# Weights loaded one head earlier, rope steps on GpSimd, and sums of squares on ScalarE, in a hybrid encoder layer

## The chip, the cores and the metric

The kernel runs on all eight cores of one Trainium2 chip, four cores to a die. Each core takes one of two sequences and a quarter of its 8192 positions as queries; it computes keys and values for the whole sequence itself, so that the cores exchange nothing. The metric is device microseconds of the slowest core. A core has five instruction queues that run independently: PE (TensorE matmul), DVE (VectorE), ACT (ScalarE), POOL (GpSimd) and SP (SyncE, here only for issuing DMAs). Each queue runs in order, and an instruction waits on semaphores of the others.

## The reference

One layer of an encoder. Two token mixers read the same normed input through one projection; mixer B is the attention that the change is next to.

```python
z = rms_norm(x, norm1_g) @ w_in
u, v, c_q, c_kv, k_rope, gate_logits = jnp.split(z, cuts, axis=-1)
# mixer A
u = gelu(u);  v = layer_norm(gelu(v), v_ln_g, v_ln_b)
y_a = (u * (w_s applied to chunks of 128 positions of v, + b_s)) @ w_a_o
# mixer B, 8 heads
cos, sin = rope_tables(positions)
q = rms_norm(rms_norm(c_q) @ w_uq);  q = [q_nope, rope(q_rope)]
k_nope, v = split(rms_norm(c_kv) @ w_ukv)
k = rms_norm([k_nope, k_rope]);      k = [k_nope, rope(k_rope)]
y_b = softmax(q k^T / sqrt(192)) v @ w_b_o       # all 8192 keys
# merge, then the channel mixer
x = x + (sigmoid(gate_A) * y_a + sigmoid(gate_B) * y_b) @ w_out
up = conv3(rms_norm(x) @ w_up) + conv_b;  val, gate = split(up)
x = x + (silu(gate) * val) @ w_down
```

The norm of a key head is taken over 192 numbers: 128 from `k_nope` of that head and 64 from the shared `k_rope`. The kernel needs only the sum of their squares for each key and head; it is applied later, as the scale of the exponential.

## The kernel before

All activations lie feature by position, with 128 features on the partitions. The kernel goes through phases with a barrier between them, and inside a phase the work is written as generators, of which two run interleaved (`interleave`, L389): each `yield` hands over to the other tile. The order in which the generators add instructions is the order of each engine's queue. A small scheduler (`Sched.add`, L95) derives the waits: every instruction names the resources that it reads and writes, and waits for the last writer and, when it writes, for the readers. Waits on an instruction of the same engine are left out for PE only (L140). PSUM banks are exclusive: reading one counts as writing it.

- **Stage A1** (phase 1, `gen_a1`, L468): 16 tiles of 512 positions. For every other tile `rope_tables` (L349) first builds the cosine and sine of 1024 positions: five DVE operations and three on ACT, and the position DMA before them. Then `gen_norm1` (L433): six squares on POOL and two on ACT (L438 to L441), a matmul with ones, Ln and Exp on ACT, eight scalings on DVE. Then the matmuls for c_kv and k_rope, the norm of c_kv (kept as `kvnT`) and the rotated `RT`. Last, for each of four blocks of 128 keys, `tk` (L510) computes `k_nope` of all eight heads into two PSUM banks, ACT squares the 1024 numbers (L518), DVE reduces them to eight sums (L520) and adds the square sum of k_rope (L522) into `ssqk`, one resource for both tiles.
- **Stage A2a** (phase 2, `gen_a2a`, L550): the same norm for the core's own queries.
- **Stage A2b** (L577 to L614): `wload` puts six DMAs of `wuq` into POOL's queue. All of them write one resource, so that each waits for the one before. Then `rope_tables` runs five times on one set of scratch tiles, and 40 units of `gen_a2b` (8 heads, 5 query tiles) compute the queries. All five tables share the resource `R_tq`, which `gen_a2b` reads.
- **Attention** (phase 3, L665 to L711): for each head 64 key blocks per query tile. The keys and values of the next head are built from `kvnT` and `wkv` by `gen_kv` (L649) during the last query tile of a head (L705); head 7 is the last, and nothing is built in it.
- **Phase 4** (L722 on): after a barrier, eight DMAs of `wC`, the weights of u and v, go into POOL's queue (L730), again one resource; behind them `gen_norm1` runs over the core's five tiles of input. Then u and v with their gating, the merge (`gen_mg`), and from phase 5 the output projection and the MLP.

Memory is one large tensor, handed out first-fit by `Mem` with tags that are freed together (L191 to L227). `wload` (L310) issues its DMAs from POOL.

Of the kernel before, what the change touches and what calls it, by code (L numbers as in the profile page):

```python
# [7 lines left out]
F32 = mybir.dt.float32  # L8
# [8 lines left out]
S = 8192  # L17
# [3 lines left out]
H = 8  # L21
# [224 lines left out]
def build(stop_after=None, dbg=None):  # L246
# [44 lines left out]
    def dve(fn, r=(), w=()):  # L291
        return sch.add("dve", fn, r, w)
# [4 lines left out]
    def dma(eng, out, in_, r=(), w=(), is_out=False, **kw):  # L297
        return sch.add(eng, lambda e: e.dma_start(out=out, in_=in_, **kw), r, w, dma=True, out=is_out)  # L298
# [8 lines left out]
            return inst  # L307
        return pe(fn, r, w)

    def wload(dst3, src, k, res):  # L310
        n = src.shape[1]
        step = 2048
        for c0 in range(0, n, step):
            c1 = min(n, c0 + step)
            for kk in range(k):
                dma("pool", dst3[:, kk, c0:c1], src[kk * 128:(kk + 1) * 128, c0:c1], w=[res], max_dma_last_dim=8192)

    def tap(name, ap, res):
        if dbg and name in dbg_out:
# [6 lines left out]
    def col(name, j=0, rows=128):  # L326
        o, w_ = COLS[name]
        return cols[0:rows, o + j:o + j + 1]
# [5 lines left out]
    R_gqk = Res("gqk")  # L334
    dve(lambda e: e.tensor_tensor(out=gqk, in0=col("qhg_n"), in1=col("khg_n"), op=ALU.mult), r=[R_cols], w=[R_gqk])

    wkv = mem.alloc(2 * 2048, BF16, "kv").rearrange("p (k n) -> p k n", k=2)
    R_wkv = Res("wkv")
    wload(wkv, wkv_d, 2, R_wkv)

    kvnT = mem.alloc(2 * S, BF16, "kv").rearrange("p (k n) -> p k n", k=2)
    R_kvn = [Res("kvn%d" % t) for t in range(16)]
    RT = mem.alloc(S, BF16, "kv")
    R_RT = [Res("RT%d" % t) for t in range(16)]
    rstdk = mem.alloc(512, F32, "kv")
    R_rstdk = Res("rstdk")
    R_Q = [[Res("Q%d_%d" % (h, j)) for j in range(5)] for h in range(H)]

    def rope_tables(pos_d, c0, n, cos_t, sin_t, scr, R_t, R_scr):  # L349
        pi_ = scr["pi"][:, 0:n]  # L350
        ang = scr["ang"][:, 0:n]
        ki = scr["ki"][:, 0:n]
        r1 = scr["r1"][:, 0:n]
        dma("sp", pi_, pos_d[0:1, c0:c0 + n].partition_broadcast(128), w=[R_scr])
        dve(lambda e: e.tensor_scalar(out=ang, in0=pi_, scalar1=col("invf"), scalar2=None, op0=ALU.mult), r=[R_cols, R_scr], w=[R_scr])
        dve(lambda e: e.tensor_scalar(out=ki, in0=ang, scalar1=1.0 / TWO_PI, scalar2=None, op0=ALU.mult), r=[R_scr], w=[R_scr])
        dve(lambda e: e.scalar_tensor_tensor(out=r1, in0=ki, scalar=-C1, in1=ang, op0=ALU.mult, op1=ALU.add), r=[R_scr], w=[R_scr])
        dve(lambda e: e.scalar_tensor_tensor(out=ang, in0=ki, scalar=-C2, in1=r1, op0=ALU.mult, op1=ALU.add), r=[R_scr], w=[R_scr])
        dve(lambda e: e.tensor_scalar(out=r1, in0=ang, scalar1=PI_SAFE, scalar2=-PI_SAFE, op0=ALU.min, op1=ALU.max), r=[R_scr], w=[R_scr])
        act(lambda e: e.activation(out=sin_t, in_=r1, func=AF.Sin, scale=col("sgn")), r=[R_scr, R_cols], w=[R_t])  # L360
        act(lambda e: e.activation(out=ang, in_=r1, func=AF.Sin, scale=0.5), r=[R_scr], w=[R_scr])
        act(lambda e: e.activation(out=ang, in_=ang, func=AF.Square), r=[R_scr], w=[R_scr])
        dve(lambda e: e.tensor_scalar(out=cos_t, in0=ang, scalar1=-2.0, scalar2=1.0, op0=ALU.mult, op1=ALU.add), r=[R_scr], w=[R_t])

    def rstd_from_ssq(ps_ap, n_feat, lnv, out_ap, r, w_ln, w_out):
        act(lambda e: e.activation(out=lnv, in_=ps_ap, func=AF.Ln, scale=1.0 / n_feat, bias=epsc), r=list(r) + [R_eps], w=[w_ln])
# [101 lines left out]
    def gen_a1(t):  # L468
# [37 lines left out]
        for j in range(4):  # L506
            kt = t * 4 + j
            kk = slice(kt * 128, (kt + 1) * 128)

            def tk(e, kk=kk):  # L510
                inst = None
                for half in range(2):
                    for c in range(2):
                        inst = e.matmul(PB[b1 + half], lhsT=kvnT[:, c, kk], rhs=wkv[:, c, half * 512:(half + 1) * 512], start=(c == 0), stop=(c == 1))
                return inst
            pe(tk, r=[R_kvn[t], R_wkv], w=[PR[b1], PR[b2]])
            yield
            AC(o.sqK, psum[:, b1 * 512:(b1 + 2) * 512], AF.Square, r=[PR[b1], PR[b2]], w=[o.R_sqK])  # L518
            yield
            sch.add("dve", (lambda e, o_=ssqk[:, kt * 8:(kt + 1) * 8], i_=o.sqK.rearrange("p (a b) -> p a b", a=8): e.tensor_reduce(out=o_, in_=i_, axis=AX.X, op=ALU.add)),  # L520
                    r=[o.R_sqK], w=[R_ssqk])
            TS("dve", ssqk[:, kt * 8:(kt + 1) * 8], ssqk[:, kt * 8:(kt + 1) * 8], PB[b0][:, j:j + 1], None, ALU.add, None, r=[PR[b0], R_ssqk], w=[R_ssqk])  # L522
            yield

# [141 lines left out]
        gen_kv(0, g)  # L666
    qorder = [4, 0, 1, 2, 3]
    heads = range(H) if stop_after != "B1" else range(1)
    for h in heads:
        for qi, j in enumerate(qorder):  # L670
            d0, n, _ = QTILES[j]
            cs = slice(d0, d0 + n)
# [48 lines left out]

    sch.phase = 4  # L722
    sch.barrier()
    mem.free("Q", "B", "kv")
    XT = [(0, 512), (512, 512), (1024, 512), (1536, 512), (2048, 256)]
    xnq = mem.alloc(8 * NXQ, BF16, "xnq").rearrange("p (k n) -> p k n", k=8)
    R_xnq = [Res("xnq%d" % i) for i in range(5)]
    wCb = mem.alloc(8 * 2052, BF16, "wC")[:, 0:8 * 2048].rearrange("p (k n) -> p k n", k=8)
    R_wC = Res("wC")
    wload(wCb, wC_d[:, 0:2048], 8, R_wC)  # L730
    SLc = make_slots("c", [[0, 1, 2, 3], [4, 5, 6, 7]])

    def gen_xnq(i):
# [433 lines left out]
```

How the kernel before makes its waits and increments, by code:

```python
            def body(e, ops=ops, outs=outs):  # L177
                for op in ops:
                    for d in op.deps:
                        e.wait_ge(d.sig[0], d.sig[1])
                    inst = op.fn(e)
                    if op.sig is not None:
                        inst.then_inc(op.sig[0], 16 if op.dma else 1)
                for o in outs:
                    e.wait_ge(o.sig[0], o.sig[1])
```

## Time and profile before

| | us |
|---|---|
| median of 3 runs | 4332.82 (4330.3 to 4349.22) |
| profiled execution | 4336.19 |
| its span, slowest core | 4334.6 |

| stretch of the profiled span | us |
|---|---|
| weight loads and A1 | 0 to 575 |
| A2a | 575 to 677 |
| A2b | 677 to 895 |
| attention, 8 heads | 895 to 2829 |
| norm of phase 4 | 2829 to 2954 |
| u, v, gating | 2954 to 3270 |
| merge, output projection | 3270 to 3680 |
| MLP | 3680 to 4335 |

Over the span PE is busy 3232.5 us (75%), DVE 2410.9 (56%), ACT 2051.2 (47%) and POOL 470.8 (11%). The profile is one execution on the slowest core. A line such as L374 or L387 is that of a helper through which many instructions pass (TT, STT, TS and AC at L373 to L387, `mm` at L306, `dma` at L298), so an instruction is told by its shape and its place in time as well. "[0.66 <-DVE big L520]" after an instruction says how long its engine had been idle before it and what ended that; "issue" is idle time for which the profile shows no cause.

### The profile page before, as it was taken

What the parts mean: (1) busy time and instruction counts of PE and PEld (TensorE: products, weight loads), DVE (VectorE), ACT (ScalarE), POOL (GpSimd) and SP (SyncE); (2) the same over time, 40 slices, a digit from 0 to 9 for tenths busy, and PEclk for the clock granted to TensorE, in tenths of its full rate; (3) what the DMA queues carried; (4) which work ended last, traced back from release to release, by engine and by line L of the source; (5) the groups of instructions that cost most, each with busy time, mean ns of one, the idle gap of its engine ahead of it and who ended that gap; (6) DMA issues with size and microseconds to landing.
All of it is one profiled execution on the core that took longest, in us unless ns stands there. A gap on an engine that the chain in (4) does not pass through costs nothing.

```text
span 4334.6 us, 60739 instructions; the slowest of 8 cores (4312.5 to 4334.6 us)
## 1 busy us (share of the span) xinstructions
PE 3232.5 (75%) x16679; PEld 1462.9 (34%) x16679; DVE 2410.9 (56%) x3725; ACT 2051.2 (47%) x3374; POOL 470.8 (11%) x456
## 2 busy tenths in 40 slices
PE   2455444689898989989998989915665995778778
PEld 0112111244434344444434344302222442333333
DVE  2555544767777776767777786713221114562662
ACT  1343323577776768777776768701110111230330
POOL 1212221200000000000000000022332311000000
PEclk9677677989898999989898999956767997899999
DMA  4122121000000000000000000040004321444343
GB/s 107 57 83 83 48 78 32 1 2 1 2 1 2 1 1 1 1 1 1 2 1 1 1 1 1 1 116 22 0 1 46 35 57 39 63 63 90 51 69 66
DMA packets 127658, 133.27 MB, mean 31 GB/s; under 512 B 38240, under 2 KB 85472, under 8 KB 127328
## 3 DMA queue, kind: packets, MB, share of 16 engines
q0 software_dynamic: 88176, 54.80, 9.7%
q1 hardware_dynamic: 39152, 74.58, 5.7%
q8 instruction: 145, 2.38, 0.2%
q14 instruction: 185, 1.52, 0.1%
HBM read 175.76 MB, written 8.39 MB: 42 GB/s over the span
## 4 chain that ended last, share of the span: by engine, by line
PE 58%; DVE 18%; ACT 7%; issue 6%; DMA 5%; POOL 5%; DVEq 1%; ACTq 0%; POOLq 0%; SPq 0%
PE psum L306 40%; PE psum L692 11%; POOL big L374 5%; DVE big L378 3%; PE psum L696 3%; DVE big L710 2%; ACT big L387 2%; DVE big L1040 2%; DVE big L1038 2%; DVE big L520 2%; PE psum L794 2%; DVE psum L374 1%; DMA big<-wC 1%; PE psum L659 1%; ACT big L1036 1%
## 5 line engine op out<-in xcount | busy, mean ns | idle before, releaser
L306 PE MATMUL psum<-big 128*128 128x512 bf16 (+1 forms) x11479 | 2676.8, 356 | 775.7 <-POOL big L374 375.1
L306 PEld LDWEIGHTS psum<-big 128*128 128x128 bf16 x11479 | 1032.7, 102 | 2019.4 <-issue 1083.0
L689 ACT ACTIVATE big<-psum,big 128x512 bf16<-128x512 f32 (+1 forms) x2560 | 1466.7, 602 | 503.1 <-PE psum L306 455.8
L374 DVE TENSOR_TENSOR psum<-big,psum 128x512 f32<-128x512 bf16 (+1 forms) x1880 | 1108.2, 589 | 422.5 <-ACT big L689 292.9
L692 PE MATMUL psum<-big 128*128 128x512 bf16 (+1 forms) x2560 | 868.9, 342 | 131.5 <-DVE big L711 61.0
L387 ACT ACTIVATE big<-psum 128x512 bf16<-128x512 f32 (+5 forms) x345 | 221.7, 645 | 665.2 <-PE psum L306 470.9
L374 POOL TENSOR_TENSOR big<-big 128x512 bf16<-128x512 f32 (+5 forms) x326 | 374.4, 1153 | 994.1 <-DVE big L378 307.4
L692 PEld LDWEIGHTS psum<-big 128*128 128x128 bf16 x2560 | 256.3, 100 | 431.2 <-issue 189.4
L378 DVE SCALAR_TENSOR_TENSOR big<-big,psum 128x512 bf16<-128x512 f32 (+2 forms) x248 | 173.5, 704 | 351.0 <-ACT psum L387 327.3
L374 DVE TENSOR_TENSOR big<-psum,big 128x512 f32<-128x512 f32 (+3 forms) x156 | 91.4, 596 | 363.4 <-ACT big L387 155.1
L387 ACT ACTIVATE big<-big 128x512 bf16<-128x512 f32 (+4 forms) x135 | 78.0, 579 | 380.5 <-POOL big L374 307.8
L298 POOL DMA_DIRECT2D big<-wC x24 | 18.3, 761 | 2090.5 <-DVE big L711 1978.4
L696 PE MATMUL psum<-big 128*128 128x512 bf16 (+1 forms) x640 | 219.3, 343 | 0.0
L1036 ACT ACTIVATE big<-psum,big 128x1024 f32<-128x1024 f32 x88 | 103.4, 1202 | 196.5 <-PE psum L306 136.7
L378 DVE SCALAR_TENSOR_TENSOR big<-psum,big 128x512 f32<-128x512 f32 (+3 forms) x199 | 128.7, 675 | 104.2 <-ACT big L387 101.2
L1038 DVE SCALAR_TENSOR_TENSOR big<-psum,big 128x1023 f32<-128x1023 f32 x88 | 112.5, 1279 | 85.7 <-ACT big L1036 68.8
L1048 ACT ACTIVATE big<-big 128x1024 f32<-128x1024 f32 x44 | 46.5, 1057 | 221.8 <-DVE big L1046 221.8
L710 DVE RECIPROCAL big<-psum 128x512 f32<-128x512 f32 (+1 forms) x40 | 108.8, 2721 | 54.4 <-PE psum L709 44.0
L821 PE MATMUL psum<-big 128*128 128x128 bf16 x144 | 40.9, 284 | 111.1 <-POOL big L374 111.1
L1040 DVE SCALAR_TENSOR_TENSOR big<-psum,big 128x1023 f32<-128x1023 f32 x88 | 112.9, 1283 | 9.2
L652 DVE CAST big<-psum 128x512 bf16<-128x512 f32 x128 | 88.6, 692 | 30.7 <-PE psum L306 29.9
L1062 DVE TENSOR_TENSOR big<-psum,big 128x512 f32<-128x512 f32 x32 | 22.1, 692 | 137.3 <-PE psum L306 137.3
(66 smaller groups left out, 1252.5 us busy)
## 6 DMA issues: line engine op xcount, KB each, us to landing
big<-xkv SPq DMA_DIRECT2D x16, 2048.0 KB, 20.4
big<-xq SPq DMA_DIRECT2D x12, 2048.0 KB, 11.0
big<-wup POOLq DMA_DIRECT2D x44, 512.0 KB, 6.8
big<-wdn POOLq DMA_DIRECT2D x16, 704.0 KB, 9.8
out<-big SPq DMA_DIRECT2D x32, 256.0 KB, 4.5
big<-posk SPq DMA_DIRECT2D x8, 512.0 KB, 3.7
big<-wC POOLq DMA_DIRECT2D x8, 512.0 KB, 5.2
big<-wC POOLq DMA_DIRECT2D x16, 256.0 KB, 4.5
```

Source lines behind the costliest of these rows:

```text
L306: inst = e.matmul(out, lhsT=l, rhs=rh, start=(i == 0), stop=(i == n - 1))
L374: return sch.add(eng, lambda e: e.tensor_tensor(out=out, in0=in0, in1=in1, op=op), r, w)
L378: return sch.add("dve", lambda e: e.scalar_tensor_tensor(out=out, in0=in0, scalar=scalar, in1=in1, op0=op0, op1=op1), r, w)
L387: return sch.add("act", lambda e: e.activation(out=out, in_=in_, func=func, **kw), r, w)
L652: dve(lambda e: e.tensor_copy(out=KT[:, gs], in_=PB[6]), r=[PR[6]], w=[R_KT[g]])
L689: act(lambda e, sb=sb, pb=pb, kt=kt, n=n, h=h: e.activation(out=Pb[pb][:, 0:n], in_=PB[sb][:, 0:n], func=AF.Exp, scale=rstdk[:, kt * 8 + h ...
L692: pe(lambda e, ks=ks, pb=pb, kt=kt, ob=ob, n=n: e.matmul(PB[ob][:, 0:n], lhsT=VV[:, ks], rhs=Pb[pb][:, 0:n], start=(kt == 0), stop=(kt == ...
L696: pe(lambda e, pb=pb, kt=kt, n=n: e.matmul(PB[5][:, 0:n], lhsT=ones, rhs=Pb[pb][:, 0:n], start=(kt == 0), stop=False), r=[R_ones, R_P[pb]] ...
L710: dve(lambda e, n=n: e.reciprocal(out=rinv[:, 0:n], in_=PB[5][:, 0:n]), r=[PR[5]], w=[R_rinv])
L1036: sch.add("act", (lambda e, o=a, i=up, sc=col("cw1", cc), bi=col("cb", cc): e.activation(out=o, in_=i, func=AF.Identity, scale=sc, bias=bi ...
L1038: sch.add("dve", (lambda e, o=a[:, 1:1024], i0=up[:, 0:1023], sc=col("cw0", cc), i1=a[:, 1:1024]: e.scalar_tensor_tensor(out=o, in0=i0, sc ...
L1040: sch.add("dve", (lambda e, o=a[:, 0:1023], i0=up[:, 1:1024], sc=col("cw2", cc), i1=a[:, 0:1023]: e.scalar_tensor_tensor(out=o, in0=i0, sc ...
```

## The change

Three edits. The eight loads of `wC` are issued at the start of the last head's loop, into the memory of `wkv` and `kvnT`, which gets a tag of its own (`kv1`) and is freed there; the loads name the resources of both as written. In `rope_tables`, the first operation, the clamp and the cosine go from DVE to POOL; the two range-reduction steps and the index stay on DVE. In stage A1, the square of 1024 numbers becomes eight squares of 128, each with an accumulated output that is the sum for one head; the DVE reduce is gone, and the eight squares name `ssqk` as written too.

```diff
-    def wload(dst3, src, k, res):
+    def wload(dst3, src, k, res, extra_w=()):
...
-                dma("pool", dst3[:, kk, c0:c1], src[kk * 128:(kk + 1) * 128, c0:c1], w=[res], max_dma_last_dim=8192)
+                dma("pool", dst3[:, kk, c0:c1], src[kk * 128:(kk + 1) * 128, c0:c1], w=[res] + list(extra_w), max_dma_last_dim=8192)
...
-    wkv = mem.alloc(2 * 2048, BF16, "kv").rearrange("p (k n) -> p k n", k=2)
+    wkv = mem.alloc(2 * 2048, BF16, "kv1").rearrange("p (k n) -> p k n", k=2)
...
-    kvnT = mem.alloc(2 * S, BF16, "kv").rearrange("p (k n) -> p k n", k=2)
+    kvnT = mem.alloc(2 * S, BF16, "kv1").rearrange("p (k n) -> p k n", k=2)
...
-        dve(lambda e: e.tensor_scalar(out=ang, in0=pi_, scalar1=col("invf"), scalar2=None, op0=ALU.mult), r=[R_cols, R_scr], w=[R_scr])
+        pool(lambda e: e.tensor_scalar(out=ang, in0=pi_, scalar1=col("invf"), scalar2=None, op0=ALU.mult), r=[R_cols, R_scr], w=[R_scr])
         dve(lambda e: e.tensor_scalar(out=ki, in0=ang, scalar1=1.0 / TWO_PI, scalar2=None, op0=ALU.mult), r=[R_scr], w=[R_scr])
         dve(lambda e: e.scalar_tensor_tensor(out=r1, in0=ki, scalar=-C1, in1=ang, op0=ALU.mult, op1=ALU.add), r=[R_scr], w=[R_scr])
         dve(lambda e: e.scalar_tensor_tensor(out=ang, in0=ki, scalar=-C2, in1=r1, op0=ALU.mult, op1=ALU.add), r=[R_scr], w=[R_scr])
-        dve(lambda e: e.tensor_scalar(out=r1, in0=ang, scalar1=PI_SAFE, scalar2=-PI_SAFE, op0=ALU.min, op1=ALU.max), r=[R_scr], w=[R_scr])
+        pool(lambda e: e.tensor_scalar(out=r1, in0=ang, scalar1=PI_SAFE, scalar2=-PI_SAFE, op0=ALU.min, op1=ALU.max), r=[R_scr], w=[R_scr])
         act(lambda e: e.activation(out=sin_t, in_=r1, func=AF.Sin, scale=col("sgn")), r=[R_scr, R_cols], w=[R_t])
         act(lambda e: e.activation(out=ang, in_=r1, func=AF.Sin, scale=0.5), r=[R_scr], w=[R_scr])
         act(lambda e: e.activation(out=ang, in_=ang, func=AF.Square), r=[R_scr], w=[R_scr])
-        dve(lambda e: e.tensor_scalar(out=cos_t, in0=ang, scalar1=-2.0, scalar2=1.0, op0=ALU.mult, op1=ALU.add), r=[R_scr], w=[R_t])
+        pool(lambda e: e.tensor_scalar(out=cos_t, in0=ang, scalar1=-2.0, scalar2=1.0, op0=ALU.mult, op1=ALU.add), r=[R_scr], w=[R_t])
...
-            AC(o.sqK, psum[:, b1 * 512:(b1 + 2) * 512], AF.Square, r=[PR[b1], PR[b2]], w=[o.R_sqK])
+            for hh in range(8):
+                AC(o.sqK[:, hh * 128:(hh + 1) * 128], psum[:, b1 * 512 + hh * 128:b1 * 512 + (hh + 1) * 128], AF.Square,
+                   r=[PR[b1], PR[b2]], w=[o.R_sqK, R_ssqk], accum_out=ssqk[:, kt * 8 + hh:kt * 8 + hh + 1])
             yield
-            sch.add("dve", (lambda e, o_=ssqk[:, kt * 8:(kt + 1) * 8], i_=o.sqK.rearrange("p (a b) -> p a b", a=8): e.tensor_reduce(out=o_, in_=i_, axis=AX.X, op=ALU.add)),
-                    r=[o.R_sqK], w=[R_ssqk])
             TS("dve", ssqk[:, kt * 8:(kt + 1) * 8], ssqk[:, kt * 8:(kt + 1) * 8], PB[b0][:, j:j + 1], None, ALU.add, None, r=[PR[b0], R_ssqk], w=[R_ssqk])
...
+    wC_pref = False
     for h in heads:
+        if h == H - 1 and stop_after is None:
+            mem.free("kv1")
+            wCb = mem.alloc(8 * 2052, BF16, "wC")[:, 0:8 * 2048].rearrange("p (k n) -> p k n", k=8)
+            R_wC = Res("wC")
+            wload(wCb, wC_d[:, 0:2048], 8, R_wC, extra_w=R_kvn + [R_wkv])
+            wC_pref = True
...
-    mem.free("Q", "B", "kv")
+    mem.free("Q", "B", "kv2")
+    if not wC_pref:
+        mem.free("kv1")
...
-    wCb = mem.alloc(8 * 2052, BF16, "wC")[:, 0:8 * 2048].rearrange("p (k n) -> p k n", k=8)
-    R_wC = Res("wC")
-    wload(wCb, wC_d[:, 0:2048], 8, R_wC)
+    if not wC_pref:
+        wCb = mem.alloc(8 * 2052, BF16, "wC")[:, 0:8 * 2048].rearrange("p (k n) -> p k n", k=8)
+        R_wC = Res("wC")
+        wload(wCb, wC_d[:, 0:2048], 8, R_wC)
```

`RT` and `rstdk` get the tag `kv2` in the same way.

## Rows read from the trace of the kernel before

**Rows 1.** Busy time by stretch: PE, PEld, DVE, ACT, POOL, clock, DMA, GB/s.

```profile
192.00:257.00 65.00, 32.05 (x124) 11.79 (x124) 34.42 (x46) 25.66 (x32) 14.96 (x14) 0.74 0.25 73
895.00:2829.00 1934.00, 1750.95 (x9328) 822.60 (x9327) 1411.99 (x2222) 1454.02 (x2502) 0.00 (x0) 0.92 0.00 1
```

**Rows 2.** Timeline, tail of one A1 pair: start, us, engine, line, operation, [idle before].

```profile
233.99 2.12 ACT L387 ACTIVATE big<-psum 128x1024 bf16<-128x1024 f32 x2 [2.75 <-PE psum L514]
...
235.12 1.22 DVE L520 TENSOR_REDUCE big<-big 128x8 f32<-128x1024 bf16 x1 [0.64 <-ACT big L387]
...
239.00 2.22 POOL L374 TENSOR_TENSOR big<-big 128x512 bf16<-128x512 f32 x2 [3.10 <-DMA big<-xkv]
...
248.38 0.24 DVE L383 TENSOR_SCALAR big<-big,psum 128x8 f32<-128x8 f32 x1
248.52 0.75 DVE L355 TENSOR_SCALAR big<-big 128x1024 f32<-128x1024 int32 x1
...
252.85 0.69 DVE L359 TENSOR_SCALAR big<-big 128x1024 f32<-128x1024 f32 x1
...
254.91 1.15 ACT L360 ACTIVATE big<-big 128x1024 f32<-128x1024 f32 x1
256.15 1.06 ACT L361 ACTIVATE big<-big 128x1024 f32<-128x1024 f32 x1
257.30 1.06 ACT L362 ACTIVATE big<-big 128x1024 f32<-128x1024 f32 x1
258.26 0.61 ACT L387 ACTIVATE big<-big 128x512 bf16<-128x512 f32 x1
```

**Rows 3.** Groups by shape, whole span: line, form, count, busy us, mean ns, idle.

```profile
L387 ACT ACTIVATE big<-psum 128x512 bf16<-128x512 f32 x124 | 73.9, 597 | 145.8 <-PE psum L306 141.6
...
L387 ACT ACTIVATE big<-psum 128x1024 bf16<-128x1024 f32 x64 | 65.4, 1024 | 55.1 <-DVE big L520 31.3 <-PE psum L514 22.4 <-DVE big L383 0.9
...
L374 POOL TENSOR_TENSOR big<-big 128x1024 f32<-128x1024 f32 x18 | 42.2, 2347 | 1.0 <-DVE big L384 0.2
...
L358 DVE SCALAR_TENSOR_TENSOR big<-big 128x1024 f32<-128x1024 int32 x8 | 9.8, 1225 | 0.9
...
L387 ACT ACTIVATION_READ_ACCUMULATOR big<-psum 128x1 f32 x18 | 3.5, 194 | 0.0
```

**Rows 4.** Timeline, V blocks: an activation with accumulated output and its consumer.

```profile
2975.07 1.02 ACT L387 ACTIVATE big<-psum 128x1024 f32<-128x1024 f32 x1 [2.86 <-PE psum L794]
2975.99 0.19 ACT L387 ACTIVATION_READ_ACCUMULATOR big<-psum 128x1 f32 x1
2976.29 1.23 DVE L379 SCALAR_TENSOR_TENSOR big<-big 128x1024 bf16<-128x1024 f32 x1 [22.30 <-ACT big L387]
```

**Rows 5.** Timeline, start of A1: the first squares on POOL.

```profile
62.14 2.23 POOL L374 TENSOR_TENSOR big<-big 128x512 bf16<-128x512 f32 x2
```

**Rows 6.** Timeline, query tables and the load of `wuq`.

```profile
682.17 0.49 DVE L355 TENSOR_SCALAR big<-big 128x512 f32<-128x512 int32 x1 [5.12 <-DMA big<-posq]
...
705.49 0.53 POOL L298 DMA_DIRECT2D big<-wuq  x1 [4.02 <-DMA big<-wuq]
...
723.97 0.17 DVE L363 TENSOR_SCALAR big<-big 128x2 f32<-128x2 f32 x1 [1.08 <-ACT big L362]
```

**Rows 7.** Timeline, the norm's start in A2a (first two) and in phase 4.

```profile
575.19 0.99 SPq L298 DMA_DIRECT2D big<-xq  x2
...
607.06 5.00 DVE L378 SCALAR_TENSOR_TENSOR big<-big,psum 128x512 bf16<-128x512 f32 x6 [34.52 <-ACT psum L387]
...
2829.50 105.56 SPq L298 DMA_DIRECT2D big<-xq  x5
2829.97 0.57 POOL L298 DMA_DIRECT2D big<-wC  x1 [1978.35 <-DVE big L711]
...
2880.82 2.23 POOL L374 TENSOR_TENSOR big<-big 128x512 bf16<-128x512 f32 x2
...
2896.81 13.31 DVE L378 SCALAR_TENSOR_TENSOR big<-big,psum 128x512 bf16<-128x512 f32 x16 [67.45 <-ACT psum L387]
```

More of the change, by code:

```diff
@@ L335, in build @@
     dve(lambda e: e.tensor_tensor(out=gqk, in0=col("qhg_n"), in1=col("khg_n"), op=ALU.mult), r=[R_cols], w=[R_gqk])
-    wkv = mem.alloc(2 * 2048, BF16, "kv").rearrange("p (k n) -> p k n", k=2)
+    wkv = mem.alloc(2 * 2048, BF16, "kv1").rearrange("p (k n) -> p k n", k=2)
     R_wkv = Res("wkv")
     wload(wkv, wkv_d, 2, R_wkv)
-    kvnT = mem.alloc(2 * S, BF16, "kv").rearrange("p (k n) -> p k n", k=2)
+    kvnT = mem.alloc(2 * S, BF16, "kv1").rearrange("p (k n) -> p k n", k=2)
     R_kvn = [Res("kvn%d" % t) for t in range(16)]
-    RT = mem.alloc(S, BF16, "kv")
+    RT = mem.alloc(S, BF16, "kv2")
     R_RT = [Res("RT%d" % t) for t in range(16)]
-    rstdk = mem.alloc(512, F32, "kv")
+    rstdk = mem.alloc(512, F32, "kv2")
     R_rstdk = Res("rstdk")
```

## The prediction

> **What bounds the kernel now.** I read the slices by stage first, to see which stretches have an engine that is nearly full, then the chain of waits, then the timeline of the stretches that the diff touches. The reader should see two kinds of stage. In attention PE, ACT and DVE are all busy most of the time and POOL executes nothing at all [rows 1]. In stage A1 no engine reaches six tenths [rows 1]: a pair of tiles takes 65 us, eight pairs in all, and its length is the chain of hand-offs from engine to engine. A cost there counts in full when it lies on that chain, however idle the engine is on average.
>
> The chain of an A1 pair has a tail which all three A1 edits touch [rows 2]. From 233.99 ACT squares eight 1024-wide K blocks (four per tile), and DVE reduces each: reduce 1.22, add 0.24, one block per 1.67 us or so, until the last add ends at 248.62. The tail lasts 14.63 us and DVE sets its rate; ACT waits. Then DVE starts the next pair's rope table at 248.52, ACT does its three operations, and at 258.26 the next pair's third square starts on ACT. The first two squares of that pair were done on POOL at 239.00, in the shadow of the tail.
>
> **Fused sum of squares: from DVE to ACT.** Removed per block: one ACT square of 1024 and one DVE reduce. Added: eight ACT squares of 128, each with an accumulated output. Price of one: a PSUM-read square costs 1.024 us at 1024 and 0.597 at 512 [rows 3], so 0.834 ns per element and 0.277 us at 128. An accumulated output is a second instruction of 0.194 us [rows 3], but it starts before its activation ends: 2975.07 + 1.02 = 2976.09, the read ends at 2976.18, and the consumer follows at 2976.29 [rows 4]. So the read adds 0.09. All eight squares write the same two resources, and the scheduler leaves out same-engine waits only on PE, so each square waits for the one before: two dependent activations stand 0.09 apart (254.91 + 1.15 to 256.15) [rows 2]. Together 0.46 us, 3.66 us for a block instead of 1.02.
>
> Both tiles now write `ssqk` from ACT, and the DVE add of one tile waits for the last square of the other, because they share that one resource. So a round is two blocks of squares, then the two adds with a hand-off each (0.11 + 0.24 + 0.10 + 0.24 = 0.69), then about 0.14 back to ACT. Four rounds: 8 x 3.66 + 4 x 0.69 + 3 x 0.14 = 32.4 us against 14.63, **+17.8 us per pair, +142 us in eight**. The reduces that DVE loses (1.22 each) give nothing back beyond this, since ACT is now the rate. The matmuls of the next block fit under the other tile's 3.66 us. Bounds: 0.37 us each if the dependence costs no gap (+98 us); 0.61 if the read adds its whole 0.194 and the gap is the 0.14 of a hand-off between engines (+220 us). I take 0.46, because each of its three terms has a row.
>
> **Rope on POOL, stage A1.** No row shows a one-input tensor_scalar on POOL. From below, the DVE form is 0.69 to 0.75 at 1024 [rows 2]; I exclude a gain over DVE, since for two inputs of 1024 POOL takes 2.347 and DVE 1.225 [rows 3]. From above, POOL's two-input form is the dearer kind, at 2.347. I take 1.4, the DVE price times 1.92, the ratio of those two; call it P. The Trainium skill (GPSIMD Engine Reference, section Engine selection) calls one-input work on this engine roughly line rate; at its 1.2 GHz that would be an estimated 0.85 us plus dispatch, and the final sum some 15 us smaller. No run here shows which holds.
>
> Step by step after the last add: the first rope operation runs early on POOL, which saves 0.75 and a gap (0.85); the clamp costs P in place of 0.69. The cosine was off the chain (DVE did it while ACT went on). Now it stands ahead of the next tile's squares in POOL's own queue, as does the whole table, so the first two squares (2.22 [rows 2]) lose their cover. The chain grows by -0.85 - 0.69 + P + 0.1 + P + 0.1 + 2.22 + 0.1 = 0.98 + 2P = 3.8 us, for seven pairs **+26 us** (bounds 17 to 40). The first pair has no tail to hide in: its table was finished on DVE during the weight load, and POOL's squares started at 62.14, as soon as its loads let it go [rows 5]. Now the whole table begins there: the 9.84 us from 248.52 to the end of the last ACT operation (257.30 + 1.06 [rows 2]), with 0.75 and 0.69 replaced and the cosine added, three steps at P: 8.6 + 3P = **+13 us** (11 to 16). Stage A1: +142 + 26 + 13 = +181.
>
> **Rope on POOL, stage A2b.** The same function builds five query tables, one after another on one set of scratch tiles. POOL's queue holds the six serialised `wuq` loads ahead of them: the first table started on DVE at 682.17, while the sixth load is issued at 705.49 and frees POOL at 706.02 [rows 6]. That is 23.9 us of start lost. Each of the four 512-wide tables then pays 3 x (0.86 - 0.45) more, with 0.86 again 1.92 times DVE's (0.49 for the first form [rows 6], about 0.43 for the others). The two-wide one pays nothing. ACT's first query squares stand behind the tables' activations, and all readers wait for the fifth table, whose last operation starts at 723.97 [rows 6]. Sum **+29 us** (24, if POOL is as fast as DVE, to 33 at 1.2, half the two-input price).
>
> **Prefetch of wC.** Before, eight loads sit in POOL's queue from 2829.97 on, each waiting for the one before; POOL's first square starts only at 2880.82 although the inputs had been asked for at 2829.50 [rows 7]. After, the loads are issued when the last K/V build has read `kvnT`, one head earlier; POOL is empty there [rows 1] and a head lasts some 242 us (1934 / 8), against the 51 us that the loads took. So they cost nothing; without that cover they would cost what they cost now. What is late next is the input: stage A2a is the same norm without such loads, and there the first DVE scaling follows 31.9 us after the issue (575.19 to 607.06), here 67.3 us (2829.50 to 2896.81) [rows 7]. Gain **-35 us** (31 to 39, as the input lands a few us later or sooner). The later tiles of the stage wait for inputs that are asked for only when a slot is free, so they move along and give no more.
>
> **Sum.** 181 + 29 - 35 = **+175 us**. The profiled execution took 4336.19 (span 4334.6 and 1.6 around it), which gives 4511; it stands 3.4 above the median, 4332.8, on which the forecast is set: **4507**. Ends: 98 + 17 + 11 + 24 - 39 = +111 (4444) and 220 + 40 + 16 + 33 - 31 = +278 (4611).
>
> **Rivals.**
> 1. *The squares overlap.* Neighbours run as an independent pair does, each starting 0.1 us before the last one ends, as the read does [rows 4]. Then 0.277 + 0.194 - 0.2 = 0.27 per square, a block is 2.2, the tail 20.5, +47 us in A1 in place of +142: 4412. The gap of 0.09 between dependent activations [rows 2] speaks against it. The Trainium skill (ScalarE: Activation LUTs, section What ACT_TABLE_LOAD costs) states that back-to-back ACTIVATEs overlap by about 93 ns; the start of the read agrees, the dependent pair doesn't. 10%.
> 2. *Not slower.* Place: the A1 tail, which gets shorter once ACT passes a block at well under DVE's pace. Everything else sums to +33 (26 + 13 + 29 - 35), so the tail must drop by 4.1 us per pair, to 10.5, to break even; with its 3.2 us of hand-offs that is 0.91 us a block, 0.11 us per square with its read. Were squares to stream at the bare element rate with the reads hidden under them (128 x 0.834 ns = 0.107 us), the tail would be 10.0 and the whole 4329; with the other terms at their low ends 4309. A read of 0.194 [rows 3] that the next square waits for speaks against it. 3%.
> 3. *The prefetch doesn't hide.* If the loads still landed after the barrier, the -35 is gone: 4542. An empty POOL queue over the whole of attention speaks against it. 6%.
> 4. *ACT pays in full.* Each read and each wait as for a hand-off between engines, the upper bound above, with POOL's one-input forms as dear as its two-input ones: near 4611. 9%.
>
> **How the numbers follow.** My forecast has 72%. The range leaves out rival 1 and the outermost of rival 4: 4440 to 4600. More than 0.5% faster (21.7 us, about what a measurement of this kernel can tell from no change): 2%; within it 3%; slower 95%.
>
> **What would show it.** In the profile after: 512 squares of 128 from PSUM with 512 accumulator reads, starting 0.46 us apart; no reduces; an A1 pair near 87 us in place of 65; POOL's first rope operation in the query stage right after the last `wuq` load and that stage 29 us later; the `wC` loads in the last head, and the first square some 12 to 16 us after the barrier. The forecast is wrong if squares start at 0.3 us or less apart, if their rounds run beside the next pair's norm, or if a POOL rope operation takes over 2.4 us.

## The result, and the profile after the change

The changed kernel is slower: the ratio of its time to that of the kernel before is 1.0352, with a 95% interval of 1.0331 to 1.0374, which is +152 us on 4332.8 (143 to 162). The two profiled executions stand at 4336.19 and 4492.5 (span 4491.0), 156 apart. The forecast was +175, 4507 in the range 4440 to 4600. Executions in which a whole die was held at a lower granted clock are left out of all comparisons here.

The stages can be measured by SP, which issues the first input of each stage as soon as the stage before lets it:

| from, to (us) | before | after | difference | forecast |
|---|---|---|---|---|
| start to end of A1 | 575.2 | 749.7 | +174.5 | +181 |
| A2a | 102.1 | 99.0 | -3.1 | 0 |
| A2b and attention | 2152.2 | 2188.7 | +36.5 | +29 |
| norm of phase 4 | 131.4 | 88.8 | -42.6 | -35 |
| u, v, gating, merge | 589.7 | 590.3 | +0.7 | 0 |
| output projection, MLP | 784.0 | 774.6 | -9.4 | 0 |

The last row is no effect of the change: the same stage took 775 to 784 us on the eight cores of the kernel before, and 776 to 782 in the profiles of the first six experiments below, three of which leave most of the change out. The first row ends, after, at this line; before, at 575.19 [rows 7].

```profile
749.67 74.05 SPq L298 DMA_DIRECT2D big<-xq  x5
```

The page after, busy time and the chain of waits (shares by engine, then by line). The activations of L387, the squares among them, now carry 6% of the chain in place of 2%, and the reduce of L520, which had 2% of it, is gone.

```profile
PE 3266.7 (73%) x16679; PEld 1468.8 (33%) x16679; DVE 2306.2 (51%) x3622; ACT 2178.9 (49%) x4334; POOL 521.3 (12%) x495
...
PE 56%; DVE 16%; ACT 11%; issue 7%; POOL 5%; DMA 4%; DVEq 1%; ACTq 0%; POOLq 0%; SPq 0%
```

Busy time in one A1 pair after (columns as in [rows 1]). The pair is 85.5 us long where it was 65, DVE is busy 22.5 of it in place of 34.4, ACT 40.7 in place of 25.7: the work moved, and the engine that received it now sets the pace.

```profile
180.14:265.68 85.54, 36.26 (x125) 12.40 (x126) 22.53 (x36) 40.66 (x151) 19.83 (x17) 0.64 0.18 56
```

The tail of an A1 pair after, a timeline, which answers to [rows 2].

```profile
198.39 0.28 ACT L387 ACTIVATE big<-psum 128x128 bf16<-128x128 f32 x1 [2.74 <-PE psum L514]
198.57 0.20 ACT L387 ACTIVATION_READ_ACCUMULATOR big<-psum 128x1 f32 x1
198.86 0.28 ACT L387 ACTIVATE big<-psum 128x128 bf16<-128x128 f32 x1
...
200.28 2.84 POOL L355 TENSOR_SCALAR big<-big 128x1024 f32<-128x1024 int32 x1
...
205.55 0.20 ACT L387 ACTIVATION_READ_ACCUMULATOR big<-psum 128x1 f32 x1
205.86 0.24 DVE L383 TENSOR_SCALAR big<-big,psum 128x8 f32<-128x8 f32 x1 [6.97 <-ACT big L387]
206.27 0.24 DVE L383 TENSOR_SCALAR big<-big,psum 128x8 f32<-128x8 f32 x1 [0.18 <-DVE big L383]
206.65 0.28 ACT L387 ACTIVATE big<-psum 128x128 bf16<-128x128 f32 x1 [0.90 <-DVE big L383]
...
230.49 0.58 DVE L383 TENSOR_SCALAR big<-big,psum 128x8 f32<-128x8 f32 x2 [7.61 <-ACT big L387]
...
234.49 1.04 POOL L359 TENSOR_SCALAR big<-big 128x1024 f32<-128x1024 f32 x1 [31.38 <-DVE big L358]
...
240.50 1.04 POOL L363 TENSOR_SCALAR big<-big 128x1024 f32<-128x1024 f32 x1 [4.97 <-ACT big L362]
241.52 2.22 POOL L374 TENSOR_TENSOR big<-big 128x512 bf16<-128x512 f32 x2
243.83 0.63 ACT L387 ACTIVATE big<-big 128x512 bf16<-128x512 f32 x1 [3.48 <-POOL big L374]
```

Read it in three steps. Squares start 0.47 apart (198.39, 198.86). After sixteen of them DVE adds twice, the second add 0.41 after the first, and only then may ACT go on, 0.90 after its last read ended. From 198.39 to the end of the last add, 230.49 + 0.58, the tail takes 32.68 us, against 14.63 [rows 2]. After it come the table's steps with POOL among them, and the third square of the next pair starts 12.76 us after the last add (243.83 - 231.07), where it was 9.64 (258.26 - 248.62 [rows 2]).

The new operations by shape (columns as in [rows 3]):

```profile
L387 ACT ACTIVATE big<-psum 128x128 bf16<-128x128 f32 x512 | 142.4, 278 | 88.1 <-PE psum L514 21.9 <-DVE big L383 20.5
L387 ACT ACTIVATION_READ_ACCUMULATOR big<-psum 128x1 f32 x530 | 104.1, 196 | 0.2
L355 POOL TENSOR_SCALAR big<-big 128x1024 f32<-128x1024 int32 x8 | 22.8, 2844 | 0.0
L363 POOL TENSOR_SCALAR big<-big 128x1024 f32<-128x1024 f32 x8 | 8.4, 1044 | 39.9 <-ACT big L362 39.9
L359 POOL TENSOR_SCALAR big<-big 128x1024 f32<-128x1024 f32 x8 | 8.3, 1038 | 223.5 <-DVE big L358 223.5
L355 POOL TENSOR_SCALAR big<-big 128x512 f32<-128x512 int32 x4 | 6.3, 1564 | 11.2 <-DMA big<-posq 11.1
L363 POOL TENSOR_SCALAR big<-big 128x512 f32<-128x512 f32 x4 | 2.5, 618 | 11.1 <-ACT big L362 11.1
```

Before, the same clamp of 512 numbers on DVE:

```profile
L359 DVE TENSOR_SCALAR big<-big 128x512 f32<-128x512 f32 x4 | 1.7, 427 | 0.4
```

The start of A1 after, POOL alone, which answers to [rows 5]: the last weight load, the three table operations, the first squares. They start 13.6 us after POOL is free of the loads, where before they followed at once.

```profile
56.42 0.53 POOL L298 DMA_DIRECT2D big<-wA  x1 [3.54 <-DMA big<-wA]
56.98 2.86 POOL L355 TENSOR_SCALAR big<-big 128x1024 f32<-128x1024 int32 x1
...
70.56 2.22 POOL L374 TENSOR_TENSOR big<-big 128x512 bf16<-128x512 f32 x2
```

The query stage after, which answers to [rows 6]: the stage's first input, the sixth `wuq` load, the first table operation right behind it, and the last one of the fifth table.

```profile
848.68 72.28 SPq L298 DMA_DIRECT2D big<-posq  x5
...
877.36 0.53 POOL L298 DMA_DIRECT2D big<-wuq  x1 [3.72 <-DMA big<-wuq]
877.93 1.57 POOL L355 TENSOR_SCALAR big<-big 128x512 f32<-128x512 int32 x1
...
925.80 0.19 POOL L363 TENSOR_SCALAR big<-big 128x2 f32<-128x2 f32 x1 [1.14 <-ACT big L362]
```

The stage ends where attention begins. Its first exponentials, before and after, stand 203.3 and 233.1 us behind the stage's first input (677.28 before, 848.68 after):

```profile
880.61 0.57 ACT L689 ACTIVATE big<-psum,big 128x2 bf16<-128x2 f32 x3 [28.73 <-issue]
...
1081.79 0.57 ACT L696 ACTIVATE big<-psum,big 128x2 bf16<-128x2 f32 x3 [28.89 <-PE psum L306]
```

The first and last of the eight `wC` loads in POOL's queue, and the start of phase 4, which answer to [rows 7]. The last load is issued 194 us before the stage asks for its input at 3037.34; POOL then waits for that input alone, and the first scaling follows 25.2 us after the issue, before 67.3.

```profile
2801.70 0.61 POOL L298 DMA_DIRECT2D big<-wC  x1 [1749.06 <-issue]
...
2843.09 0.53 POOL L298 DMA_DIRECT2D big<-wC  x1 [5.38 <-DMA big<-wC]
...
3037.34 38.97 SPq L298 DMA_DIRECT2D big<-xq  x4
3045.56 2.22 POOL L374 TENSOR_TENSOR big<-big 128x512 bf16<-128x512 f32 x2 [201.94 <-DMA big<-xq]
...
3062.54 13.32 DVE L378 SCALAR_TENSOR_TENSOR big<-big,psum 128x512 bf16<-128x512 f32 x16 [25.73 <-ACT psum L387]
```

### The profile page after: what moved, and what is told of

Same layout as the page of the kernel before. It is cut to its first block, busy times and chain, and to the rows that moved or that the text cites. A ratio compares the mean times of both kernels' runs of the same rounds, so it can differ in the third digit from the quotient of the medians.

```text
span 4491.0 us, 61954 instructions; the slowest of 8 cores (4465.3 to 4491.0 us)
## 1 busy us (share of the span) xinstructions
PE 3266.7 (73%) x16679; PEld 1468.8 (33%) x16679; DVE 2306.2 (51%) x3622; ACT 2178.9 (49%) x4334; POOL 521.3 (12%) x495
## 4 chain that ended last, share of the span: by engine, by line
PE 56%; DVE 16%; ACT 11%; issue 7%; POOL 5%; DMA 4%; DVEq 1%; ACTq 0%; POOLq 0%; SPq 0%
PE psum L306 37%; PE psum L699 11%; ACT big L387 6%; POOL big L374 5%; DVE big L378 3%; PE psum L703 2%; DVE big L717 2%; DVE big L1050 2%; DVE big L1048 2%; PE psum L804 2%; DVE psum L374 1%; PE psum L659 1%; ACT big L1046 1%; DVE big L1059 1%; PE psum L716 1%
## 5 line engine op out<-in xcount | busy, mean ns | idle before, releaser
L387 ACT ACTIVATE big<-psum 128x128 bf16<-128x128 f32 (+5 forms) x793 | 299.0, 378 | 700.6 <-PE psum L306 468.7
L378 DVE SCALAR_TENSOR_TENSOR big<-big,psum 128x512 bf16<-128x512 f32 (+2 forms) x248 | 173.6, 704 | 345.0 <-ACT psum L387 288.4
L387 ACT ACTIVATE big<-big 128x512 bf16<-128x512 f32 (+4 forms) x135 | 78.4, 582 | 311.4 <-POOL big L374 248.7
L514 PE MATMUL psum<-big 128*128 128x512 bf16 x256 | 100.0, 533 | 115.8 <-ACT big L387 114.8
L383 DVE TENSOR_SCALAR big<-big,psum 128x8 f32<-128x8 f32 x64 | 15.1, 236 | 242.9 <-ACT big L387 238.9
```

Source lines behind the costliest of these rows:

```text
L378: return sch.add("dve", lambda e: e.scalar_tensor_tensor(out=out, in0=in0, scalar=scalar, in1=in1, op0=op0, op1=op1), r, w)
L387: return sch.add("act", lambda e: e.activation(out=out, in_=in_, func=func, **kw), r, w)
```

## The experiments

Three of them do one part of the change alone, the next four undo one suspected cost in the changed kernel, and the last follows a gain that the others pointed to. "Added" and "removed" in the diffs are against the kernel that each names.

**1. The early loads of wC alone** (the kernel before, with this part of the diff only).

```
+        if h == H - 1 and stop_after is None:
+            mem.free("kv1")
...
+            wload(wCb, wC_d[:, 0:2048], 8, R_wC, extra_w=R_kvn + [R_wkv])
```

> The kernel before with the early wC loads alone. Theory: the loads cost nothing in the last head and the norm of phase 4 starts when its input lands. In the profile after the change the stretch from the issue of xq to the first DVE scaling is 25.2 us against 67.3 before, so 42 us less: 4333 - 42 = 4291. The last stage (from the third group of xq loads to the end) also came out some 10 us shorter in the profile after, 774.6 against 784.0. If the early loads or the other memory layout cause that, it shows here too: about 4281. Rival: the loads disturb attention in the last head and give part back: 4300 or more.

Measured: ratio 0.9908 (0.9884 to 0.9932), times 4288.5 to 4299.1, so -40 us. Its timeline at the start of phase 4:

```profile
2828.50 1.01 SPq L298 DMA_DIRECT2D big<-xq  x2
2839.45 2.22 POOL L374 TENSOR_TENSOR big<-big 128x512 bf16<-128x512 f32 x2 [206.31 <-DMA big<-xq]
...
2856.72 3.30 DVE L378 SCALAR_TENSOR_TENSOR big<-big,psum 128x512 bf16<-128x512 f32 x4 [28.75 <-ACT psum L387]
```

28.2 us from issue to first scaling, 39.1 less than before. From the `posq` issue to this one the kernel takes 2157.1 us, against 2152.2 before, so the loads disturb the last head by 5 us at most; over the eight cores the mean is 2147.1, against 2148.9, so no cost shows. This part is a gain, and nothing late in the kernel takes it back.

**2. The rope steps on POOL alone** (the kernel before, three operations moved).

```diff
-        dve(lambda e: e.tensor_scalar(out=ang, in0=pi_, ...
+        pool(lambda e: e.tensor_scalar(out=ang, in0=pi_, ...
...
-        dve(lambda e: e.tensor_scalar(out=r1, in0=ang, ...
+        pool(lambda e: e.tensor_scalar(out=r1, in0=ang, ...
...
-        dve(lambda e: e.tensor_scalar(out=cos_t, in0=ang, ...
+        pool(lambda e: e.tensor_scalar(out=cos_t, in0=ang, ...
```

> The kernel before with the three rope operations on POOL alone. Theory: queue order on POOL is the price. First table of A1 behind the weight loads +13.6, seven later tables +2.9 each (20), query tables behind the wuq loads and at POOL's prices +30: 4333 + 64 = 4397. Rival: with the short tail of the kernel before, POOL's first operation (2.84 us on POOL) no longer hides and each pair pays more, up to 2 us: 4411. Rival: only the query tables cost: 4363.

Measured: ratio 1.0133 (1.009 to 1.0177), times 4388.9 to 4391.9, so +58 us, where +64 was expected; A1 ends 35.5 later than before (610.7 against 575.2), A2b and attention take 22.5 more.

The query stage itself, up to the first exponential, grew by 30.2 us in the mean of the eight cores (202.5 to 232.7), as expected; attention took 8.7 less in this execution (1946.4 to 1937.7), for which no run here shows a reason.

**3. The fused sums alone** (the kernel before, eight squares in place of square and reduce).

```diff
-            AC(o.sqK, psum[:, b1 * 512:(b1 + 2) * 512], AF.Square, r=[PR[b1], PR[b2]], w=[o.R_sqK])
+            for hh in range(8):
+                AC(o.sqK[:, hh * 128:(hh + 1) * 128], ..., accum_out=ssqk[:, kt * 8 + hh:kt * 8 + hh + 1])
```

> The kernel before with the eight squares with accumulated output alone. Theory: the tail of a pair grows from 14.6 to 32.7 us, eight pairs, +144: 4477. Rival: the length of the tail is partly due to the rope on POOL standing in the same stretch, so alone it costs less, 4450 or under. If the edits add up, the three parts sum to -42 + 64 + 144 = +166, against +152 to +156 measured together.

Measured: ratio 1.0347 (1.0234 to 1.046), times 4468.1, 4476.9 and 4507.2; A1 ends 143.5 later than before (718.7), all other stages are within 5 us of before. The ratio's interval is wide, so the +144 of A1 is used: with the two parts above, -40 + 58 + 144 = +162 against the whole's +152 (143 to 162). Within that interval the parts add up, and so they do in A1 alone: 35.5 + 143.5 = 179.0 against 174.5.

**4. A resource of its own for each tile's sums** (the changed kernel).

```diff
-    R_ssqk = Res("ssqk")
+    R_ssq2 = [Res("ssqk0"), Res("ssqk1")]
```

> The changed kernel, with a resource of its own on ssqk for each of the two tiles (they write different columns). Theory: the adds of one tile no longer hold the squares of the other, ACT squares without a break, 64 x 0.461 + 0.5 = 30 us of tail in place of 32.7: 8 x 2.7 = 22 us less, 4489 - 22 = 4467. Rival: the hand-offs hide under matmuls or other waits: 4489, no change.

Measured: ratio 1.0319 (1.0274 to 1.0363), times 4468.7 and 4474.9, some 18 below the changed kernel; A1 ends at 720.65, 29.0 earlier. The adds of a tail (timeline, first, second and last of eight):

```profile
202.05 0.78 DVE L383 TENSOR_SCALAR big<-big,psum 128x8 f32<-128x8 f32 x1 [3.47 <-ACT big L387]
205.59 0.24 DVE L383 TENSOR_SCALAR big<-big,psum 128x8 f32<-128x8 f32 x1 [2.76 <-ACT big L387]
...
226.59 0.23 DVE L383 TENSOR_SCALAR big<-big,psum 128x8 f32<-128x8 f32 x1 [3.24 <-ACT big L387]
```

They now come one by one beside the other tile's squares, and the tail is 28.7 us (from 198.08) in place of 32.7. So the shared resource costs 4 us a pair; the squares themselves, 3.5 us a block, are the rest.

**5. The eight squares without waits between them** (the changed kernel; one queue entry, so that the scheduler sets no wait inside it).

```diff
-            for hh in range(8):
-                AC(o.sqK[:, hh * 128:(hh + 1) * 128], ...
+            def sq8(e, kt=kt):
+                inst = None
+                for hh in range(8):
+                    inst = e.activation(out=o.sqK[:, hh * 128:(hh + 1) * 128], ...
+                return inst
+            act(sq8, r=[PR[b1], PR[b2]], w=[o.R_sqK, R_ssqk])
```

> The changed kernel, with the eight squares of a block put into the queue as one entry, so that none waits for the one before; the DVE add waits for the last. Theory: the wait between squares is what costs. Neighbours then overlap by 0.1 as the read does with its square, 0.27 per square, tail 20.5 in place of 32.7, 8 x 12.2 = 97 us less: 4392. In between: only the gap of 0.09 goes, 0.37 per square, tail 27, 4442. Rival: the read of the accumulator has to finish before the next square may start, wait or no wait: 0.46 and 4489.

Measured: ratio 1.0167 (1.0147 to 1.0187), times 4407.8 to 4410.0, some 81 below the changed kernel. Its timeline, three instructions of one block:

```profile
189.58 0.27 ACT L521 ACTIVATE big<-psum 128x128 bf16<-128x128 f32 x1
189.74 0.20 ACT L521 ACTIVATION_READ_ACCUMULATOR big<-psum 128x1 f32 x1
189.83 0.28 ACT L521 ACTIVATE big<-psum 128x128 bf16<-128x128 f32 x1
...
209.95 0.58 DVE L383 TENSOR_SCALAR big<-big,psum 128x8 f32<-128x8 f32 x2 [4.75 <-ACT big L521]
```

Squares now start 0.25 apart, each before the read of the one before has ended, and the tail is 21.2 us (from 189.31 to 210.53) in place of 32.7. A1 ends at 663.2, 86.5 earlier than in the changed kernel. So 0.21 of the 0.46 us of a square is the wait for its neighbour, which the scheduler sets because they name the same resources. The kernel is still slower than before: eight squares with their reads are 2.2 us a block, where DVE passed one per 1.67.

The Trainium skill (ScalarE: Activation LUTs, section What ACT_TABLE_LOAD costs) has back-to-back ACTIVATEs overlap by about 93 ns. The trace agrees where no wait stands between, for squares and the reads between them: the read starts 0.11 before its square ends (189.58 + 0.27 against 189.74), and the next square 0.11 before the read ends (189.74 + 0.20 against 189.83). Where a wait does, the next square starts 0.09 after the read's end (198.57 + 0.20 against 198.86).

**6. The six wuq loads unchained** (the changed kernel; each load has a resource of its own, and the query matmuls read all six). Run twice.

```diff
+                if parts is not None:
+                    parts.append(Res("part"))
+                    dma("pool", dst3[:, kk, c0:c1], ..., w=[parts[-1]], max_dma_last_dim=8192)
...
-    wload(wuq, wuq_d, 3, R_wuq)
+    R_wuqs = []
+    wload(wuq, wuq_d, 3, R_wuq, parts=R_wuqs)
```

> The changed kernel, with the six wuq loads on a resource each, so that POOL issues them without waiting for the one before. Theory: the query tables are late only because POOL waits in its queue for the loads (877.93 - 848.68 = 29.3 us); POOL is free after some 4 us, the first table waits for its positions (5 us): 24 us less, 4489 - 24 = 4465. Rival: six loads at once take bandwidth from the positions and wuq lands later than the tables: 4480 to 4489.

> The changed kernel with its six wuq loads unchained, once more, for an interval. Theory: the -24 of the gate at the query tables carries through to the end, 4465, ratio to the kernel before 1.030. Rival: the stage after takes it back (the queries wait for the matmuls or the weights anyway), 4489, ratio 1.035.

Measured in the first: one time, 4465.7. In the second: 4469.6, 4469.9, 4472.9 and one of 4531.7, ratio 1.0368 (1.0266 to 1.0469). That interval is too wide to tell 1.030 from 1.035; the profile does it. Of the second run:

```profile
849.83 3.27 POOL L298 DMA_DIRECT2D big<-wuq  x6 [8.27 <-DVE big L382]
855.68 1.56 POOL L359 TENSOR_SCALAR big<-big 128x512 f32<-128x512 int32 x1 [2.57 <-DMA big<-posq]
...
904.11 0.19 POOL L367 TENSOR_SCALAR big<-big 128x2 f32<-128x2 f32 x1 [1.13 <-ACT big L366]
```

The tables now wait for the positions, not for the weights, and end 54.7 us after the stage's first input (849.46), in place of 77.1; the first exponential follows 209.8 us after it, in place of 233.1 (mean of the eight cores 208.2 and 232.4, so the gate is worth 24.2, as expected). The stage and attention take 2155.2 us from one SP issue to the other, against 2188.7 in the changed kernel and 2148.5 in the first of these runs: the stage after takes nothing back.

**7. The first rope operation with a constant scalar** (the changed kernel, with the per-partition scalar replaced, to price the operation; this kernel leaves out the rotary angles).

```diff
-        pool(lambda e: e.tensor_scalar(out=ang, in0=pi_, scalar1=col("invf"), ...
+        pool(lambda e: e.tensor_scalar(out=ang, in0=pi_, scalar1=0.01, ...
```

> The changed kernel with the first rope operation on POOL multiplying by one constant in place of a value per partition; the rotary angles are left out by that. It separates why this operation took 2.84 us on POOL where the clamp and the cosine of the same size took 1.04. If the int32 input is the cause: 2.84 stays, time as the changed kernel. If the scalar per partition is the cause: near 1.04, query tables 4 x 0.95 = 4 us sooner.

Only the duration of the operation is read here. The group by shape:

```profile
L355 POOL TENSOR_SCALAR big<-big 128x1024 f32<-128x1024 int32 x8 | 22.2, 2776 | 0.0
```

2776 ns, against 2844 with the scalar from a column. The column makes 0.07 of it. At 512 numbers it is 1494 against 1564, so the price for each further number stays at 2.5 ns with either scalar, where the clamp and the cosine pay 0.83 (1038 and 612, 1044 and 618). What is left to set this operation apart from those two is its int32 input; the same operation on floats was not run.

**8. The early loads of wC, and all chained weight loads unchained** (the kernel before with part 1, and `wkv`, `wA`, `wuq` and `wout` loaded as in experiment 6). Run twice, the second time for its stages.

```diff
-    wload(wA, wA_d, 8, R_wA)
+    R_wAs = []
+    wload(wA, wA_d, 8, R_wA, parts=R_wAs)
...
-    wload(wout, wout_d, 8, R_wout)
+    R_wouts = []
+    wload(wout, wout_d, 8, R_wout, parts=R_wouts)
```

> The kernel before with the early wC loads, and with every load of wkv, wA, wuq and wout on a resource of its own, so that POOL issues them one behind the other without a wait. Theory: what the change gained at wC lies in other places too, where loads that wait for each other stand in POOL's queue ahead of squares or of loads that are needed sooner. Start of A1: first square at 62 in the kernel before, at some 35 to 40 here (25 less). Merge: the second set of weights stands behind eight wout loads that took 38 us one by one, some 30 less. 4291 - 55 = 4236. Rival: the loads are bound by bandwidth and together they land no sooner: 4291.

> The same kernel as in the run before this one (the early loads of wC alone, the rest as before, and every load of wkv, wA, wuq and wout on a resource of its own), once more, for its stages. Its three times were 4252 to 4259, some 36 below the early loads alone. Theory: the gain is two gates in POOL's queue that go. At the start POOL's first squares stand at 62 in the kernel before, behind eight chained loads; here they wait only for the input, which landed by 44: stage A1 should end 18 earlier, at 556 in place of 573.6. In the merge the eight chained wout loads took some 35 us ahead of POOL's next work; 15 less from the vlng load to the xq load of phase 5. Together -33. The query stage should give nothing, since its tables are on DVE and end after the sixth wuq load in any case: 2157 from the posq load to the xq load of phase 4, as with the early loads alone. Rival: the gain is spread over all stages as less traffic beside the matmuls, with no stage more than 8 shorter.

Measured: ratio 0.9814 (0.9795 to 0.9833), times 4251.9 to 4259.2, and 4269.3 in the second run. This beats both kernels, by 80 us and by 234. Against the early loads alone it is some 37 less, where the first expectation had 55. The second run on core 5, POOL's timeline at the start and in the merge:

```profile
2.79 4.25 POOL L298 DMA_DIRECT2D big<-wA  x8
41.98 2.22 POOL L379 TENSOR_TENSOR big<-big 128x512 bf16<-128x512 f32 x2 [34.94 <-DMA big<-xkv]
...
3233.18 4.27 POOL L298 DMA_DIRECT2D big<-wout  x8
```

The eight `wA` loads take POOL 4 us in place of some 47, and the first squares wait for the input alone. Against core 5 of experiment 1, A1 ends 18.4 earlier (SP's issue at 556.44 and 574.82), A2a takes 2.3 less, and the stretch from the `vlng` load to the `xq` load of phase 5 takes 572.2 us in place of 592.2, as the second expectation had it in sign and nearly in size (-18 and -15). In the mean of the eight cores the two are -17.9 and -18.9. A2b and attention take 9 more (2156.0 and 2146.9), less than the cores of experiment 1 differ among themselves there (2139.0 to 2157.1). The slowest core, core 0, shows less: its A1 ends at 569.6, with three pairs of 68 us at a granted clock of 0.65 to 0.67.

## Why the prediction was right

- **Squares: right, and the largest term.** Forecast 0.46 a square, 32.4 a tail, +142; measured 0.46 to 0.47, 32.7, 8 x 18.05 = +144. Both parts of the argument that could have been a story were shown by taking them away: the wait between neighbours (experiment 5, -11.5 a tail) and the shared `ssqk` (experiment 4, -4 a tail). Alone, this part cost +144 (experiment 3). The terms came out one by one, too: 0.28 the square, 0.10 of the read behind its end (198.57 + 0.20 against 198.39 + 0.28), 0.09 the gap.
- **Rival 1 was wrong of this kernel, and right of the hardware.** Its 0.27 per square is nearly what experiment 5 shows, 0.25. It was kept out by a software wait, as the dependent pair in [rows 2] had told. Rival 2, squares at 0.11, is excluded by the same 0.25, and rival 4, squares at 0.61 with every POOL form near 2.35, by the measured 0.46 and 1.04.
- **Rope in A1: the mechanism right, P too high.** Of the table's six DVE operations (L355 to L359 and L363; the section on the kernel before counts five) three moved. 0.98 + 2P per pair was forecast with P = 1.4; measured P = 1.04, and the chain after the tail grew by 12.76 - 9.64 = 3.1, which is 0.98 + 2 x 1.04. Seven pairs give +22 in place of +26. The first pair's 8.6 + 3P came out at 13.6, forecast 13, by luck, since two errors stood against each other: two steps at 1.04, and a first operation at 2.84. With 8 x 18.05 + 7 x 3.1 + 13.6 = 179.7, and the first weight loads done 5.2 us earlier in this execution (56.42 against 61.60; on the eight cores before they end between 56.8 and 62.2), A1 comes to +174.5, as measured.
- **The mis-sized term in the rope part** is "the DVE price times 1.92" for all three forms. The clamp and cosine were 1.43 to 1.5 times DVE's price (0.61 against 0.43 at 512, 1.04 against 0.69 at 1024), the first one 3.2 to 3.8 times (1.56 against 0.49, 2.84 against 0.75). With 2.84 a sign came true that the prediction had named as proof against itself, a rope operation of over 2.4 us; its price for that form was wrong by a factor of two, and the sum held because of where the operation stands. The Trainium skill's line-rate rule (GPSIMD Engine Reference, section Engine selection), 0.85 us plus dispatch as an estimate, agrees with the two forms that read floats (1.04, of which 0.83 ns for each further number, experiment 7) and not with the one that reads integers. In A1 the dear operation stayed hidden in the tail (200.28), where it costs nothing; in A2b it is on the path.
- **Rope in A2b: right.** The gate was forecast at 23.9, and each 512-wide table at 1.23. Measured to the last table operation: 77.1 us after the stage's first input, 46.7 before (723.97 - 677.28), so +30.4; the first operation starts 24.4 later from the stage's start (29.25 against 4.89), and each table costs 1.07 + 0.18 + 0.19 = 1.44. Experiment 6 removes the gate and gets 22 of it back. From the stage's start to the end of attention the profile shows +36.5. Of this 29.8 stand before the first exponential (203.3 and 233.1), and 6.7 in attention itself, where the cores of one execution differ by more: 1941.5 to 1951.1 us before, 1942.5 to 1955.6 after. In the mean of the eight cores the stage costs +29.9 and attention +1.0, so the 6.7 are no cost of the tables.
- **wC: right in sign, 4 to 7 low.** -35 was forecast from the norm of A2a, whose input took longer; here it landed 8.2 us after the issue (11.0 in experiment 1), and the gain was 39 alone and 42 in the changed kernel. The first square came sooner than the 12 to 16 us that the prediction names as a sign. Rival 3 is excluded: the loads were over long before the barrier.
- **The sum.** +175 against +152 to +156. In the two profiled executions the terms account for 174.5 + 36.5 - 42.6 = +168, and stages that the change leaves alone differ by -12 (A2a -3.1, gating and merge +0.7, the last stage -9.4). Of the 19 us by which the forecast was too high, 7 come from A1 with its earlier weight loads and 12 from those stages; the misses of A2b and `wC` cancel. In the mean of all eight cores nothing has to cancel: A1 +173.6 against 181, the query stage +29.9 against 29, the norm -41.5 against -35, and -5.6 in all else, which the change leaves alone; total +156.

## What to carry to other kernels

Before work moves to an idle engine, ask whether it lies on the chain that sets the length of its stage, and what is queued ahead of it and behind it there: a query table with 2.8 us of work for POOL started 24 late, behind a queue of weight loads. A fused accumulation that turns one wide instruction into eight narrow ones pays eight fixed costs and, if all eight name one resource, eight waits. The cheap gains were in the queues: loads issued a stage earlier, and loads that don't wait for each other, gave 80 us without changing any arithmetic.

## What the runs showed beyond that

POOL's one-input operation on 1024 numbers took 2.84 us from int32 and 1.04 from f32, while on DVE the two differ by 0.75 against 0.69. Each number beyond 512 costs POOL 2.5 ns from int32 and 0.83 from f32 (experiment 7).

TensorE's granted clock in A1 fell from 0.74 [rows 1] to 0.64 once ACT set the pace, with PE busy 42% of the pair in place of 49%; with the fused sums alone it was 0.62 between 100 and 500 us, with the rope alone 0.73. The matmuls for `k_nope` took 533 ns (page after) in place of 388 (the same group before):

```profile
L514 PE MATMUL psum<-big 128*128 128x512 bf16 x256 | 100.0, 533 | 115.8 <-ACT big L387 114.8
```

It cost nothing that can be seen on the chain: the terms of A1 add up without it, since these matmuls lie under the other tile's squares.

A DVE add that takes 0.24 us elsewhere took 0.78 when it fell into POOL's 2.84 us operation (experiment 4, 202.05; the add ends at 202.83, POOL's operation at 202.80), and 0.57 in experiment 2, below; the reduce beside the same operation there kept its 1.22. What holds the add up was not tested.

```profile
254.59 2.84 POOL L355 TENSOR_SCALAR big<-big 128x1024 f32<-128x1024 int32 x1
255.16 0.57 DVE L383 TENSOR_SCALAR big<-big,psum 128x8 f32<-128x8 f32 x1
...
255.82 1.22 DVE L520 TENSOR_REDUCE big<-big 128x8 f32<-128x1024 bf16 x1
```
